# One gate phase a layer with 128-column products, half of the spread gates through DRAM, in a two-layer trunk with PEER experts

### What does this kernel compute?

```python
def block(args):                         # for blocks of 128 tokens
    xb, ib, gb = args
    ub = jnp.take(u, ib, axis=0)         # u, v: (16384, 1024)
    vb = jnp.take(v, ib, axis=0)
    act = jax.nn.gelu(jnp.einsum('td,ted->te', xb, ub))
    return jnp.einsum('te,ted->td', gb * act, vb)
...
expert_idx = i1 * PEER_N_KEYS + i2       # 128 x 128 product keys
shift, scale, gate = ada_params(c, w, b, 3)   # silu(c) @ w + b, one row for all tokens
```

### What does the change do?

- One gate phase a layer for all 128 first keys: the products are 128 columns wide, a unit of 8 tokens fills two PSUM banks, and there are two such buffers in place of four. VectorE multiplies the first 64 keys' part into the activations as before; ScalarE copies the other 64 keys' part (`stage_gates`) into staging buffers, which go to DRAM in blocks of 16 tokens and come back in blocks of 8 keys during the stream.
- The rest of the layer is one stream: 12 `v` chunks, 32 pairs of `v` and `u`, 20 `v` chunks. Activations of the second half go into freed places, and VectorE weighs each chunk by itself (`weigh_chunk`) between its takes.
- VectorE's first-key one-hot becomes two instructions of 128x1024 a unit in place of eight of 128x64; ScalarE's Relu is one instruction a unit.
- `ada_second` uses 32 equal rows, in four column tiles that each sum a quarter of the contraction; the four parts are added on VectorE after a trip through DRAM.
- The load of one row of gains moves from before the second layer's dense part to behind its gate phase.

```diff
-WINDOWS = 2
+G_BUFS = 3
+G_KEYS = 8
+G_TOK = 16
+PER_G = G_KEYS * P // CW
+A_FREE = G_BUFS * PER_G
+A_RING = W_PAIRS - A_FREE
-G1_AT = (352, 340)
+WEIGH_AT = ((52, 7), (16, 7))
+LATER = ([("v", n) for n in range(A_FREE)] +
+         [e for m in range(W_PAIRS) for e in (("v", A_FREE + m), ("u", W_PAIRS + m))] +
+         [("v", n) for n in range(A_FREE + W_PAIRS, PAIRS)])
...
 # SyncE
+            def put_gates(L):
+                groups = DT // G_TOK
+                for g in range(groups):
+                    sp.wait_ge(staged, UNITS_G * L + 2 * g + 2)
+                    sp.dma_start(spread[L, g], g_stage[L][g % 2]).then_inc(g_put[g % 2], 16)
+                for b in range(2):
+                    sp.wait_ge(g_put[b], 8 * groups * (L + 1))
+            def fetch_gates(L, b):
+                n = G_KEYS * L + b
+                if b < G_BUFS:
+                    d_done(sp, pos_v(L, A_FREE - 1))
+                if n >= G_BUFS:
+                    sp.wait_ge(weighed, W_PAIRS * L + PER_G * (b - G_BUFS + 1) if b >= G_BUFS else W_PAIRS * L)
+                sp.dma_start(g_back[n % G_BUFS], spread[L, :, :, b * G_KEYS:(b + 1) * G_KEYS, :].rearrange(
+                    "g p k j -> p g k j")).then_inc(g_got_back[n % G_BUFS], 16)
...
 # TensorE
-            def gate_products(L, w):
+            def gate_products(L):
                 pe.wait_ge(sel_ok, DENSE * (L + 1))
                 for u in range(UNITS_G):
-                    n = UNITS_G * (WINDOWS * L + w) + u
-                    if n >= 4:
-                        pe.wait_ge(c_ok, n - 3)
+                    n = UNITS_G * L + u
+                    if n >= 2:
+                        pe.wait_ge(c_ok, n - 1)
+                        pe.wait_ge(staged, n - 1)
                     pe.wait_ge(ohg_ok, n + 1)
                     pe.wait_ge(oh2_ok, n + 1)
                     for j in range(U_TOK):
-                        mm = pe.matmul(ps[u % 4][:, j * W_KEYS:(j + 1) * W_KEYS], oh2[:, u % 2, j, :],
-                                       ohg[:, u % 2, j, :], start=True, stop=True)
+                        mm = pe.matmul(ps[2 * (u % 2) + j // 4][:, j % 4 * NK:(j % 4 + 1) * NK], oh2[L][u % 2][:, j, :],
+                                       ohg[u % 2][:, j, :], start=True, stop=True)
                     mm.then_inc(g_mm, 1)
...
 # TensorE, ada_second
-                    row_product(n % 2, wring[:, n % 2]).then_inc(w_used[n % 2], 1)
+                    for k in range(0, KB, CT):
+                        for j in range(CT):
+                            mm = pe.matmul(ps[n % 2][32 * j:32 * j + 32, 0:CW], sB[:, k + j, 0:32], wring[:, n % 2, k + j, :],
+                                           start=(k == 0), stop=(k == KB - CT), tile_position=(0, 32 * j),
+                                           skip_group_check=True)
+                    mm.then_inc(w_used[n % 2], 1)
...
 # ScalarE
-            def second_hot(L, w):
+            def second_hot(L):
                 for u in range(UNITS_G):
...
+                    hot = oh2[L][u % 2]
                     for j in range(U_TOK):
-                        me(act.activation(oh2[:, u % 2, j, :], iota_keys, ACT.Abs, scale=-1.0,
+                        me(act.activation(hot[:, j, :], iota_keys, ACT.Abs, scale=-1.0,
                                           bias=sel_T[:, 1, u * U_TOK + j:u * U_TOK + j + 1]))
+                    if u > 0:
+                        stage_gates(L, u - 1)
                     me.sync()
-                    for j in range(0, U_TOK, 4):
-                        ins = act.activation(oh2[:, u % 2, j:j + 4, :], oh2[:, u % 2, j:j + 4, :], ACT.Relu,
-                                             scale=-1.0, bias=one)
-                    ins.then_inc(oh2_ok, 1)
+                    act.activation(hot, hot, ACT.Relu, scale=-1.0, bias=one).then_inc(oh2_ok, 1)
+                stage_gates(L, UNITS_G - 1)
+            def stage_gates(L, u):
+                g = u * U_TOK // G_TOK
+                if g >= 2:
+                    act.wait_ge(g_put[g % 2], 16 * (DT // G_TOK // 2 * L + g // 2))
+                act.wait_ge(c_ok, UNITS_G * L + u + 1)
+                at = u * U_TOK % G_TOK
+                act.activation(g_stage[L][g % 2][:, :, at:at + U_TOK], g_ps[u % 2][:, W_KEYS:NK, :],
+                               ACT.Copy).then_inc(staged, 1)
...
 # VectorE
-            def window_gates(L, w, beside):
+            def window_gates(L, beside):
                 for u in range(UNITS_G + 1):
                     if u < UNITS_G:
-                        first_hot(L, w, u)
+                        first_hot(L, u)
                     if u > 0:
                         beside(u - 1)
-                        weigh_acts(L, w, u - 1)
+                    if u < UNITS_G:
+                        first_hot_gates(u)
+                    if u > 0:
+                        weigh_acts(L, u - 1)
+            def weigh_chunk(L, m):
+                n = G_KEYS * L + m // PER_G
+                dve.wait_ge(g_got_back[n % G_BUFS], 16 * (n // G_BUFS + 1))
+                dve.wait_ge(at_ok, PAIRS * L + W_PAIRS + m + 1)
+                s = act_slot(W_PAIRS + m)
+                at = act_s[:, s:s + 2, :].rearrange("p k (g j) -> p k g j", j=G_TOK)
+                c = 2 * (m % PER_G)
+                dve.tensor_tensor(at, at, g_back[n % G_BUFS][:, :, c:c + 2, :].rearrange("p g k j -> p k g j"),
+                                  ALU.mult).then_inc(weighed, 1)
```

More of the change, by code:

```diff
@@ L77 @@
 PER_TILE = 2 * SLOTS
-WINDOWS = 2
 PAIRS = NK * NK // CW
-W_PAIRS = PAIRS // WINDOWS
-W_KEYS = NK // WINDOWS
+W_PAIRS = PAIRS // 2
+W_KEYS = NK // 2
+G_BUFS = 3
[4 more added lines that the diff above has]
+A_RING = W_PAIRS - A_FREE
+CT = 4
 DSLOTS = 3
@@ L205, in bass_trunk @@
         d_v = [m.rearrange("p (b n) -> p b n", b=2) for m in dring]
-        ohg = rows[:, 0, :].rearrange("p (b j k) -> p b j k", b=2, j=U_TOK)
-        oh2 = rows[:, 1:3, :].rearrange("p a b -> p (a b)").rearrange("p (b j k) -> p b j k", b=2, j=U_TOK)
+        ohg = [rows[:, r, :].rearrange("p (j k) -> p j k", j=U_TOK) for r in (0, 1)]
+        oh2 = [[rows[:, r, :].rearrange("p (j k) -> p j k", j=U_TOK) for r in (2, HOT_ROW[L])] for L in range(2)]
+        g_stage = [[dring[(2 * PAIRS * L + W_PAIRS + 2) % DSLOTS][:, b * D:(b + 1) * D].rearrange(
+            "p (k j) -> p k j", j=G_TOK) for b in range(2)] for L in range(2)]
+        g_back = [act_s[:, b * G_KEYS:(b + 1) * G_KEYS, :].rearrange("p k t -> p (k t)").rearrange(
+            "p (g k j) -> p g k j", k=G_KEYS, j=G_TOK) for b in range(G_BUFS)]
+        g_ps = [psum[:, 2 * b:2 * b + 2, :].rearrange("p a b -> p (a b)").rearrange("p (j k) -> p k j", j=U_TOK)
+                for b in range(2)]
         bs = rows[:, 0, 0:NT * SLOTS].rearrange("p (t h k) -> p t h k", t=NT, h=PH)
@@ L294, in bass_trunk @@
         at_ok, ohg_ok, oh2_ok, g_mm, c_ok = sem("at_ok"), sem("ohg_ok"), sem("oh2_ok"), sem("g_mm"), sem("c_ok")
+        staged, weighed = sem("staged"), sem("weighed")
+        g_put = [sem(f"g_put{b}") for b in range(2)]
+        g_got_back = [sem(f"g_got_back{b}") for b in range(G_BUFS)]
         y_ok, stored = sem("y_ok"), sem("stored")
@@ L316, in pos_first, with pos_v, pos_u, act_slot @@
             return 2 * PAIRS * L + n
[L318 to L325, removed]
+        def pos_v(L, n):
+            return 2 * PAIRS * L + W_PAIRS + LATER.index(("v", n))
+        def pos_u(L, m):
+            return 2 * PAIRS * L + W_PAIRS + LATER.index(("u", W_PAIRS + m))
+        def act_slot(n):
+            return 2 * n if n < W_PAIRS else 2 * (A_FREE + (n - W_PAIRS) % A_RING)
         @block.sync
@@ L360, in dense @@
                     stream_u(L, pos_first(L, i), n)
[L361 to L365, removed]
+                for i, (kind, n) in enumerate(LATER):
+                    if i == 2:
+                        put_gates(L)
+                    if i == A_FREE + DSLOTS - 1:
+                        for b in range(G_BUFS):
+                            fetch_gates(L, b)
+                    if kind == "u" and (n - W_PAIRS) % PER_G == 0 and n - W_PAIRS >= G_BUFS * PER_G:
+                        fetch_gates(L, (n - W_PAIRS) // PER_G)
+                    (stream_v if kind == "v" else stream_u)(L, 2 * PAIRS * L + W_PAIRS + i, n)
             weights(0, C_DENSE0, True)
             dense(0, C_DENSE0)
-            for n in range(W_PAIRS - DSLOTS, W_PAIRS):
-                d_done(sp, pos_last(0, n))
+            for n in range(PAIRS - DSLOTS, PAIRS):
+                d_done(sp, pos_v(0, n))
             weights(C_DENSE0, N_CHUNKS)
@@ L635, in dense_sums @@
                         for half in range(2):
-                            mm = pe.matmul(ps[4 + 2 * d + half], act_s[:, 2 * n + b, d * P:(d + 1) * P],
+                            mm = pe.matmul(ps[4 + 2 * d + half], act_s[:, act_slot(n) + b, d * P:(d + 1) * P],
                                            d_v[p % DSLOTS][:, b, half * 512:(half + 1) * 512],
```

(76 more changed lines are left out.)

33 lines of the change are left out of this document (20 added, 13 removed).

### What did one profiled run look like?

How to read it: one execution, slowest core, us unless ns; L and a number is a source line. 1 busy time by engine, 2 the same in 40 slices (tenths; PEclk the granted TensorE clock), 3 DMA queues, 4 the chain that set the end, 5 groups by cost and what they waited for, 6 DMA issues and landing times.

```text
span 3742.4 us, 36605 instructions
## 1 busy us (share of the span) xinstructions
PE 3328.5 (89%) x12604; PEld 2379.4 (64%) x12604; DVE 2293.8 (61%) x5084; ACT 780.7 (21%) x1979; POOL 1210.7 (32%) x1028
## 2 busy tenths in 40 slices
PE   7998887799899999999959988899779999969993
PEld 6447565688876666864446567578667666649441
DVE  0215579960986663786651325478698866679667
ACT  1101100000940000740022331110075000039000
POOL 0000123360246663136600000012631366652664
PEclk9999999999579999669969979999956999965997
DMA  8125368896479998479921105257963799984997
GB/s 323 62 80 201 123 237 320 293 382 223 141 269 411 411 411 321 137 252 409 411 93 68 45 25 209 93 186 250 413 218 126 292 411 411 412 331 141 378 410 306
DMA packets 222807, 957.81 MB, mean 256 GB/s; under 512 B 23473, under 2 KB 23729, under 8 KB 189105
## 3 DMA queue, kind: packets, MB, share of 16 engines
q0 software_dynamic: 147456, 536.94, 38.4%
q1 hardware_dynamic: 72224, 404.78, 28.5%
q10 hardware_dynamic: 2962, 13.99, 0.9%
HBM read 953.44 MB, written 2.16 MB: 255 GB/s over the span
## 4 chain that ended last, share of the span: by engine, by line
PE 45%; DMA 25%; DVE 13%; ACT 8%; POOL 5%; issue 4%; DVEq 0%; SPq 0%; ACTq 0%; POOLq 0%
DMA big<-in_v,idx 14%; PE psum L626 12%; PE psum L663 7%; PE psum L636 6%; PE psum L474 5%; DMA big<-in_u,idx 5%; POOL big L1553 5%; PE psum L440 4%; DMA wring<-in_wstream 4%; ACT rows L866 4%; PE psum L386 3%; PE psum L548 2%; ACT rows L870 2%; DVE hs L1312 2%; PE psum L521 1%
## 5 line engine op out<-in xcount | busy, mean ns | idle before, releaser
L1553 POOL DMA_INDIRECT big<-in_u,idx x512 | 608.1, 1188 | 1837.6 <-DVE dots L1302 955.4
L1312 DVE SCALAR_TENSOR_TENSOR hs<-big,dots,hs 128x1024 f32<-128x1024 f32 x512 | 654.1, 1285 | 300.3 <-DMA big<-in_v,idx 298.8
L1553 POOL DMA_INDIRECT big<-in_v,idx x512 | 602.4, 1177 | 660.7 <-DVE hs L1312 452.7
L1302 DVE CUSTOM_DVE_ANT_0 big<-big,hs 128x1024 f32<-128x1024 f32 x512 | 620.1, 1223 | 206.4 <-DMA big<-in_u,idx 198.3
L636 PE MATMUL psum<-wring,big 128*128 128x512 f32 x1376 | 605.7, 596 | 1.6 <-DVE big L1362 1.6
L626 PE MATMUL psum<-hT,wring 128*128 128x256 f32 x2720 | 599.4, 380 | 7.7 <-DMA wring<-in_d 7.7
L626 PEld LDWEIGHTS psum<-hT,wring 128*128 128x128 f32 x2720 | 518.0, 190 | 96.7 <-issue 28.1
L663 PE MATMUL psum<-rows 128*128 128x64 f32 x2048 | 466.4, 423 | 73.7 <-DVE rows L1353 39.7
L663 PEld LDWEIGHTS psum<-rows 128*128 128x128 f32 x2048 | 446.3, 330 | 94.7 <-issue 94.7
L636 PEld LDWEIGHTS psum<-wring,big 128*128 128x128 f32 x1376 | 263.0, 191 | 314.7 <-issue 310.6
L843 ACT ACTIVATE big<-psum 128x512 f32<-128x512 f32 x128 | 76.5, 597 | 1271.0 <-PE psum L626 1271.0
(11 more groups left out here) (175 smaller groups left out, 2337.4 us busy)
## 6 DMA issues: line engine op xcount, KB each, us to landing
wring<-in_wstream SPq DMA_DIRECT2D x116, 1024.0 KB, 4.8
wring<-in_v SPq DMA_DIRECT2D x86, 1024.0 KB, 9.3
wring<-in_d SPq DMA_DIRECT2D x85, 1024.0 KB, 7.9
rows<-in_d SPq DMA_DIRECT2D x43, 1024.0 KB, 8.0
rows<-in_v SPq DMA_DIRECT2D x42, 1024.0 KB, 9.3
big<-in_wfirst SPq DMA_DIRECT2D x8, 1024.0 KB, 22.2
big<-in_u,idx POOLq DMA_INDIRECT x512, 10.7
big<-in_v,idx POOLq DMA_INDIRECT x512, 14.0
```

What stands on the lines that cost most here:

```text
L1302: dve.tensor_tensor_reduce(buf, buf, hs[:, t, :], 1.0, 0.0, ALU.mult, ALU.add, dots[:, t, s:s + 1]).then_inc(g_used, 1)
L1312: dve.scalar_tensor_tensor(total, ring[:, q % RING, :], dots[:, t, s:s + 1], total, ALU.mult, ALU.add).then_inc(g_used, 1)
L1553: pool.indirect_dma_start(ring[:, q % RING, :], None, table, bass.IndirectOffsetOnAxis(ap=idx[:, t, s:s + 1], axis=0)).then_inc(g_got[q % ...
```

### What were the times without the change?

| | |
|---|---|
| median time | 3743.41 us |
| profiled execution | 3744.3 us, span 3742.4 us |
| TensorE busy | 3328.5 us (89%), granted clock 0.884 in the mean |
| VectorE / GpSimd / ScalarE busy | 2293.8 / 1210.7 / 780.7 us |
| DMA | 957.81 MB, mean 256 GB/s, indirect gathers 536.94 MB of it |
| second layer: gate phase 1 (2722 to 2850 us) | 128 us, 161 GB/s |
| second layer: pairs (2850 to 3334 us) | 484 us, 361 GB/s |
| second layer: gate phase 2 (3334 to 3461 us) | 127 us, 157 GB/s |
| second layer: last `v` chunks (3461 to 3715 us) | 254 us, 395 GB/s |

### What happened to the run time?

New time over old: 1.0075, so slower.

The changed kernel took 3774.14 us (median of 5, 3767.73 to 3785.5) against 3747.96 us for the kernel before in the same runs: ratio 1.0075, 95% interval 1.0047 to 1.0102. It is slower by 26 us in the medians and 28 by the ratio; the forecast had been 3720, on the faster side. The profiled execution took 3785.5 us (span 3783.7), at a mean granted clock of 0.881; it is the longest of the five, so differences between the two profiles come out up to 15 us larger than those between the medians.

A forecast was written before the change was run, and what follows sets the result against it. TensorE reaching a gate phase only after its dense chunks, then full DMA engines, set the end. Layers 0 and +25, column tiles -40, smoother streaming -10 gave about 3720 us, range 3650 to 3790.

The forecast's parts named there:

- what the read-backs cost: Gates read back from DRAM, each layer: 8.4 MB cost 20 us at 402 GB/s, with 512-byte runs perhaps 35.
- sums of about 0 and +25 us for the two layers: Net change per layer from gate phases, read-backs, takes and slack: first layer about 0, second about +25 us.
- gathers that had waited for the second gate phase: First layer: gathers no longer wait for the removed second gate phase, taking off 30 us or so.
- The chained gate unit: Remaining gate phase: two PSUM buffers with two readers make a unit a chain of 6.6 us, times 32 = 212 us.
- 128 columns would take TensorE no longer than 64 did at half clock: Gate products: weight loading bounds them at half clock, so 128 columns take the same, 3.7 us a unit.
- The column tiles of the conditioning products: Conditioning stretch of 211 us: quarter-length products turn the two-slot ring at the loads' pace, 1.3 us less per chunk, 40 us.
- the wait of VectorE that the forecast named: Conditioning stretch: VectorE waits 81.4 us for a ScalarE held by the dense chunks, so the 40 us count.
- smoother streaming: Some smoother streaming was to take off 10 us.
- The way to the other side: Column tiles do not overlap or loads already bound that stretch, and the gate unit costs 7.2 us: 3785 us; slower 0.30.

### Why was the prediction wrong?

The forecast was 3720 us, 28 us faster than the 3748 of the kernel before in these runs; the kernel took 3774, 26 slower. The direction was wrong, and the term that turned it is the price of the gates' way back from DRAM.

**The main cause.** The change takes away one gate phase of 127 to 135 us a layer, and two things give back more than that. First, the gates return from DRAM in runs of 512 bytes, ahead of the expert stream in SyncE's queue: with the same bytes laid out so that they are read back in runs of 8 KB (and written in runs of 512 bytes) the kernel takes 3689.65 us (ratio 0.9845 to the kernel before, against 1.0075), 86 us less. Second, the remaining gate phase is a chain and takes 192 and 189 us in place of 127: with ScalarE's Relu moved ahead of its copy it takes 143 us in layer one and the kernel 3676.4 us, 97 us less. With both edits it takes 3586.64 us, 191 us less, so the costs add. Either alone, taken away, would have made the change a gain. The second was in the forecast; the first is the one that was missed.

**The term that failed: what the read-backs cost.** The forecast priced 8.4 MB a layer by bandwidth, 20 us, "with 512-byte runs perhaps 35"; its sums of about 0 and +25 us for the two layers come out only with the 35, so 70 us in all. With the read-backs left out (the second half weighed with stale values) the kernel takes 3666.23 us, 110 us less than with them. With 110 in place of 70 the same sum would have given 3760 us, on the slower side. The missing part is not bytes but waiting. In front of the stream three read-backs hold SyncE's queue for 25 us, against 1.3 us with long runs; one lands after 21.5 us, against 12.6; the `u` and `v` chunks behind them are late, TensorE stands up to 22.5 us at a time, and VectorE, which takes weighing and gathers in one order, waits 349 us for activations, against 24 us. The Trainium skill, page "DMA: Bandwidth & Descriptors", section "Specifications", gives 512 B as the least transfer for line rate. The measurement is less kind: in the 60 us around three such read-backs the core moved 352 GB/s at a DMA share of 0.97, against 412 GB/s at 1.02 with runs of 8 KB; and the larger loss here, the chunks held up behind the read-backs, is not one of rate. The Trainium skill, page "DMA: Bandwidth & Descriptors", section "Why small descriptors are slow (HBM only)", tells of a fixed overhead of about 3 bus cycles a packet; for 512 bytes that is 3 on 16, an estimate of a fifth more. The longer landing, 21.5 us for 12.6, goes the same way but is far more than a fifth.

**The rest of the sum behind the gate phase was too low as well.** From the last gate product to the next norm the forecast, taken together, had the time shrink by 85 us in layer one and 60 in layer two; it shrank by 18 and 24 us in the profiles, 103 us short. Without the read-backs it shrinks by 81 and 85 us, where the forecast without their 35 us a layer comes to 120 and 95: so some 49 us of the miss are not the read-backs, 39 of them in layer one. There the forecast took off 30 us for gathers that had waited for the second gate phase; no row shows that term, and the smaller shrinking is what the profiles show in its place. The cause of these 49 us stays open. With the long runs the stretches shrink by 70 and 68 us, close to the 145 of the forecast in sum, but by luck: read-backs cheaper than 70 us stand against the 49. The gate phases, forecast 44 us too long in sum (next paragraph), hid about as much, so it is luck too that the total was off by 54 us only.

**The chained gate unit: mechanism right, size a little high.** Forecast: 3.7 us of products, 0.7 of weighing, 0.65 of copy, 1.3 of Relu, 0.3 of handovers, 6.6 us and 212 us a phase, 85 us more than before. Measured in one unit: 3.76, 0.69, 0.60, 1.14 and 0.16 of handovers, 6.35 us; in the mean 5.9 us from unit to unit in layer one and 5.8 in layer two, and phases longer by 65 and 61 us. The mean is lower because the forecast took the half clock throughout, and the granted clock was 0.65 and 0.67, with the products of some units done in 2.4 to 2.9 us. That 128 columns would take TensorE no longer than 64 did at half clock held (3.76 us for 16 instructions, 7.36 for 32 before). What the forecast did not draw from it is that the chain was a matter of order: the Relu ahead of the copy was worth 97 us by itself. VectorE's own work, 136 us of the 143 that such a phase takes, is then what bounds it.

**The column tiles of the conditioning products: right.** Forecast 40 us; with full rows put back the kernel takes 3815.35 us, 41 us more. TensorE's work in that stretch went from 145 to 78 us, though the granted clock there fell from 0.93 to 0.57, and it waited for the loads at each of the 32 chunks (86.5 us in all), as the forecast had it. The first gate product came 37 us earlier, and the wait of VectorE that the forecast named, for a ScalarE held by the dense chunks, fell from 81.4 to 46.6 us (82.7 with full rows put back). The Trainium skill, page "TensorE: Matmul & The Clock Gate", section "Part 3: Packing small matmuls — row/col tiling", says that products at different tile positions run concurrently in the array; the fall in busy time at a lower clock, with as many products of 256 columns as before, agrees.

**Half a cause: the places of the weighing.** With the weighing 20 and 24 takes later, and the gelu of the second gathered tile after the 24th chunk in place of the 30th, the kernel takes 3736.88 us, 34 us less. So part of what the late stream costs comes from VectorE meeting its weighing before it is ready, or from the 79 us that it waits for that gelu in layer one; the two were not told apart. But with the long runs VectorE's wait at the weighing goes to 24 us at the old places: the places were right for a stream on time. The forecast's 10 us for "smoother streaming" did not come: TensorE worked 521 of 574 us in layer one's stream, and 444 of 445 us in the pairs of the kernel before.

**The way to the other side was badly chosen.** It was column tiles that do not overlap, together with a gate unit of 7.2 us, for 3785 us. By the forecast's own terms that is 3720 + 40 + 38 (0.6 us in 64 units), 3798 us, above its upper bound of 3790. Neither part came (41 us gained, 5.8 to 5.9 us a unit), and the kernel became slower by a third way.

**Open.** Whether the 12 us that SyncE needs to issue a read-back, or the packets ahead of the stream's in the DMA queues, do the harm was not separated: the long runs change both. The first `v` chunk behind three read-backs hints that it is both: with the short runs it was issued at 1207.4 us and TensorE had it at 1218.6, with the long runs it was issued at 1184.1 us, 23 us earlier, and TensorE had it at 1204.8, only 14 us earlier. Moving the read-backs to another queue was not tried. Nor is it shown why the 10 us by which layer one ends later are 4 us at layer two's first gate product.

### What carries over to other kernels?

Price a transfer that is put into a stream by what it does to the queue behind it, not by its bytes: look at the run length on both sides, put the short runs on the side that has slack (here the gate phase, where the DMA engines were busy 42% of the time), and look at how long the issuing engine is held. When buffers are halved and one more reader is added to them, write the chain of one unit down and ask which step can go ahead of the wait; here two statements in the other order were worth 97 us of 3774. And where one engine in order serves two streams (weighing and gathers), a delay of the one stops the other, so its waits name the victim and not the cause.

### What did the runs show of the hardware?

- Issuing a DMA of 1 MB in 512-byte runs held SyncE's queue up to 12.3 us when several stood together, 0.47 us in the median; in 8 KB runs never over 0.47 us. The stall can also fall on the next DMA: the `u` chunk behind a read-back took 9.81 us to issue.
- In the 60 us around three such read-backs the core moved 352 GB/s at a DMA share of 0.97; with runs of 8 KB for the same megabytes 412 GB/s at 1.02.
- The same 512-byte runs on the writing side, in a stretch with DMA to spare, cost little: 3.2 us to landing in place of 2.6 for 512 KB.
- TensorE's granted clock in the gate phase was 0.50 with 64-column products issued almost without gaps (117 us busy of 127), 0.65 with 128-column products that filled 106 us of 192, and 0.77 with the Relu ahead of the copy, where they filled 86 us of 143. The 16 instructions of a unit took 3.76 us at the lower of the clock's two levels (421 ns an instruction) and 2.02 us at the higher (276 ns).
